# Order of scores against transposes in two attentions, and of row products against weight splits in the query projection

### What is the reference?

```python
# neighborhood attention (16 heads of 64; window plus 16 meta keys)
logits = jnp.concatenate([ln.reshape(B, NA_HEADS, GRID_W, kh * NA_KW), lmeta], axis=-1)
p = jax.nn.softmax(logits, axis=-1).astype(v.dtype)
# differential attention (8 heads, two maps each)
logits = (jnp.einsum('bhsqd,bhskd->bhsqk', q_blk, k).astype(jnp.float32)
          + bias.transpose(2, 0, 1).astype(jnp.float32)[None, :, None])
p = jax.nn.softmax(logits, axis=-1)
a = (p[:, :, 0] - lam * p[:, :, 1]).astype(v.dtype)
return jnp.einsum('bhqk,bhkd->bhqd', a, v)
# expert layer (8 heads, top 16 of 16384 experts per token and head)
q = (ht @ wq).reshape(t, PEER_HEADS, 2, PEER_DK)
sa = jnp.einsum('thd,hnd->thn', q[:, :, 0], keys[0]).astype(jnp.float32)
sb = jnp.einsum('thd,hnd->thn', q[:, :, 1], keys[1]).astype(jnp.float32)
...
eidx = jnp.take_along_axis(cidx, pos, axis=-1)
g = jax.nn.softmax(top, axis=-1).astype(ht.dtype)
a = jax.nn.gelu(jnp.einsum('thkd,td->thk', u_tab[eidx], ht))
return jnp.einsum('thk,thkd->td', g * a, v_tab[eidx])
```

### What does the change do?

In both attentions the scores of two items ahead are issued behind the transposes of the item (and the transpose of its packed remainder), and no longer ahead of them. In the query projection products 0 to 2 of head 0 stand between the two splits of block 2, and every later product stands one place earlier against the splits: the second split of each of the blocks 2 to 5 has one product more in front of it than it had.

```diff
--- before.py
+++ after.py
@@ -676,11 +676,11 @@
         pe.wait_ge(values_copied, 2)
         pe.wait_ge(values_spread, 2)
         for p in range(NA_PAIRS):
-            if p + 2 < NA_PAIRS:
-                scores(p + 2)
             turned(p)
             if p % 4 == 3:
                 rest_of_group(p // 4)
+            if p + 2 < NA_PAIRS:
+                scores(p + 2)
             if p == 8:
                 pe.wait_ge(mq_prob, 1)
                 pe.wait_ge(pair_copied, turn("meta", 0) - 2)
@@ -963,11 +963,11 @@
         pe.wait_ge(values_copied, 4)
         pe.wait_ge(values_spread, 4)
         for n in range(DA_N):
-            if n + 2 < DA_N:
-                scores(n + 2)
             turned(n)
             if n in DA_RESTS:
                 rest_turned(n)
+            if n + 2 < DA_N:
+                scores(n + 2)
             if n:
                 items_end(n - 1)
         items_end(DA_N - 1)
@@ -2318,19 +2318,26 @@
 
             if b == 1:
                 top(0)
-            elif 3 <= b <= 5:
-                dot(0, 4 * b - 10)
-                dot(0, 4 * b - 9)
+            elif b == 2:
+                v.wait_ge(tok_turned, 1)
+                for k in range(3):
+                    dot(0, k)
+            elif b == 3:
+                dot(0, 5)
+                dot(0, 6)
+            elif b == 4:
+                dot(0, 9)
+                dot(0, 10)
+            elif b == 5:
+                dot(0, 13)
+                dot(0, 14)
 
         def after_wq3(b, i, nb):
 
-            if b == 2:
-                v.wait_ge(tok_turned, 1)
-            if 2 <= b <= 5:
-                dot(0, 4 * b - 8)
-                dot(0, 4 * b - 7)
-            if b == 5:
-                dot(0, 14)
+            if b in (2, 3, 4):
+                dot(0, 4 * b - 5)
+                dot(0, 4 * b - 4)
+            elif b == 5:
                 dot(0, 15)
                 top(1)
         walk(v, L["wq3"], dve_split, beside_wq3, after_wq3)
```

### Where does the old version spend its time?

How to read it: one execution, slowest core, us unless ns; L and a number is a source line. 1 busy time by engine, 2 the same in 40 slices (tenths; PEclk the granted TensorE clock), 3 DMA queues, 4 the chain that set the end, 5 groups by cost and what they waited for, 6 DMA issues and landing times.

```text
span 2530.0 us, 37245 instructions
## 1 busy us (share of the span) xinstructions
PE 2192.6 (87%) x13474; PEld 1805.5 (71%) x13474; DVE 1566.9 (62%) x2847; ACT 955.2 (38%) x1715; POOL 755.9 (30%) x732
## 2 busy tenths in 40 slices
PE   7998997999999898899987999776877687887778
PEld 7998977999899795799986999773763233332323
DVE  4545547555865666685467654665676677676664
ACT  4444354444444335344345553533431212121211
POOL 0000028000810370360000000000057777776774
PEclk9999998999899899799987999895888798989999
DMA  5454524555455461365532455340289999999998
GB/s 182 169 171 154 204 101 171 187 169 168 169 205 170 137 227 40 125 218 172 175 112 96 152 190 183 125 150 1 92 308 410 409 409 409 409 410 409 409 408 317
DMA packets 154295, 551.74 MB, mean 218 GB/s; under 512 B 17344, under 2 KB 19904, under 8 KB 153152
## 3 DMA queue, kind: packets, MB, share of 16 engines
q0 software_dynamic: 80640, 293.64, 29.8%
q1 hardware_dynamic: 70512, 244.87, 29.0%
q10 hardware_dynamic: 3024, 11.69, 1.3%
HBM read 549.08 MB, written 1.05 MB: 217 GB/s over the span
## 4 chain that ended last, share of the span: by engine, by line
PE 64%; DVE 13%; DMA 13%; POOL 4%; issue 4%; ACT 2%; ACTq 0%; DVEq 0%
PE psum L429 17%; PE psum L431 17%; PE psum L430 17%; PE psum L1871 6%; DMA dab<-in_peer_u,idxs 3%; DMA space<-in_peer_u,idxs 3%; DMA freed<-in_peer_v,idxs 2%; PE psum L489 2%; DMA raw<-in_peer_v,idxs 2%; DVE wl L387 2%; DVE psum L1358 1%; POOL freed L2475 1%; POOL space L2460 1%; DMA vt<-in_peer_v,idxs 1%; DVE h L1407 1%
## 5 line engine op out<-in xcount | busy, mean ns | idle before, releaser
L387 DVE TENSOR_TENSOR wl<-raw,wh 128x1024 fp32r<-128x1024 f32 (+1 forms) x475 | 609.6, 1288 | 582.3 <-ACT wh L381 580.4
L429 PE MATMUL psum<-xh,wh 128*128 128x272 f32 (+1 forms) x2760 | 816.7, 296 | 79.4 <-DVE xl L1369 72.8
L431 PE MATMUL psum<-xh,wl 128*128 128x272 f32 (+1 forms) x2760 | 808.3, 293 | 0.0
L430 PE MATMUL psum<-xl,wh 128*128 128x272 f32 (+1 forms) x2760 | 807.0, 292 | 0.0
L381 ACT ACTIVATE wh<-raw 128x1024 fp32r<-128x1024 f32 (+1 forms) x475 | 490.8, 1037 | 511.0 <-PE psum L431 498.2
L429 PEld LDWEIGHTS psum<-xh,wh 128*128 128x128 f32 x2760 | 537.4, 195 | 90.3 <-issue 72.0
L430 PEld LDWEIGHTS psum<-xl,wh 128*128 128x128 f32 x2760 | 538.5, 195 | 0.0
L431 PEld LDWEIGHTS psum<-xh,wl 128*128 128x128 f32 x2760 | 538.2, 195 | 0.0
L2460 POOL DMA_INDIRECT space<-in_peer_u,idxs x144 | 138.1, 959 | 769.8 <-DVE idxs L2257 727.7
L1871 PE MATMUL psum<-freed,space 128*128 128x512 f32 x564 | 276.6, 639 | 78.7 <-ACT space L1706 56.2
L1871 PEld LDWEIGHTS psum<-freed,space 128*128 128x128 f32 x564 | 109.9, 202 | 242.1 <-issue 182.1
(11 more groups left out here) (310 smaller groups left out, 2357.0 us busy)
## 6 DMA issues: line engine op xcount, KB each, us to landing
raw<-in_gu SPq DMA_DIRECT2D x176, 512.0 KB, 3.8
raw<-in_dn SPq DMA_DIRECT2D x96, 512.0 KB, 4.2
space<-in_ada POOLq DMA_DIRECT2D x48, 512.0 KB, 4.5
raw<-in_up SPq DMA_DIRECT2D x32, 512.0 KB, 3.7
raw<-in_in SPq DMA_DIRECT2D x30, 512.0 KB, 3.7
raw<-in_dn SPq DMA_DIRECT2D x32, 384.0 KB, 3.2
raw<-in_na_qkv SPq DMA_DIRECT2D x24, 512.0 KB, 3.7
raw<-in_da_qkv SPq DMA_DIRECT2D x24, 512.0 KB, 4.2
```

Source lines behind the costliest of these rows:

```text
L387: v.tensor_tensor(wl[:, n % SLOTS, 0:width], raw[:, n % SLOTS, 0:width], wh[:, n % SLOTS, 0:width].bitcast(F32), ALU.subtract).then_inc(sp ...
L429: pe.matmul(dst, wh[:, s, w_], xh_, start=first, stop=False)
L430: pe.matmul(dst, wh[:, s, w_], xl_, start=False, stop=False)
L431: mm = pe.matmul(dst, wl[:, s, w_], xh_, start=False, stop=last)
```

### How long did it take before?

| | |
|---|---|
| median of 3 runs | 2529.89 us (2527.86 to 2531.85) |
| the profiled execution, its time | 2531.85 us |
| its span | 2530.0 us |
| busy: PE, DVE, ACT, POOL | 2192.6 us (87%), 1566.9 (62%), 955.2 (38%), 755.9 (30%) |
| first attention | about 322 to 367 us |
| second attention | about 957 to 1012 us |
| query projection | about 1814 to 1876 us |
| gathers and weighted sums behind it | to the end, 409 GB/s in the slices |

### Did it help?

New time over old: 1.0157, so slower.

| | before | after |
|---|---|---|
| median, 4 runs each, one chip | 2528.88 us (2525.05 to 2531.85) | 2570.07 us (2559.69 to 2574.15) |
| ratio, 95% interval | | 1.0157 (1.012 to 1.0195) |
| span of the profiled execution | 2530.0 us | 2567.8 us |

The change costs 41 us where 11 were forecast. The two traces place it. A stage is taken here from its first scores to a transpose near its end: in the first attention from L622 to L713 (the transposes of the meta tokens' outputs), in the second from L891 to L979 (the first transposes of its finished outputs).

The account below looks back on a forecast made before the run. The prediction took the second attention as bound by a VectorE-TensorE chain, the first by TensorE, the stage behind the query projection by gathers: 2529.9 + 9.5 + 0.8 + 0.5 = 2540.7 us, between 2532 and 2549 us.

Parts of the forecast that it names:

- The serial loop of the second attention: Second attention: scores behind the wait for the mix make each item a 2.8 us loop against about 1.9; 9.5 us more.
- The clock as a mere tail: Attention, far side: a TensorE that idles more may be granted a lower clock, for 6 us more.
- loses 0.8 us: First attention: TensorE is full, its work the same in either order; the first and last pairs lose about 0.8 us.
- 0.5 us: Query projection: split delayed, TensorE starves, but the gather-bound stage behind starts on head 1's index list, 0.5 us later.

### Why the prediction failed, point by point

**The main cause.** The new order costs TensorE its clock. It leaves TensorE idle in longer pieces, the granted clock falls from 1.00 to 0.50 (2.4 to 1.2 GHz), and both stages then go through matmuls that take some three quarters longer (four score matmuls 1.28 us instead of 0.73). With both attentions in the new order and transposes of the identity added that keep TensorE running while it waits, the kernel took 2545.9 us, and with some of them left out again 2542.5 us, where the change took 2570.1 us; the clock was 1.00 through both attentions, up to the last wait of the second. About 28 of the 41 us are the clock (2570.1 - 2542.5), and about 13 us are the order (2542.5 less 2529.6, the kernel before with the same transposes in its first attention). The kernels with added transposes kept the query projection in its old order; its new order, measured alone, made no measurable difference.

**The serial loop of the second attention: right in mechanism, somewhat small in size.** The prediction said that scores issued behind the wait for the mix make one chain of wait, transposes, scores, logits and mix, 2.8 us an item, 9.5 us in all. At full clock the loop took 2.94 us an item, the transposes holding 0.37 us of it where 0.25 were taken, and the stage took 64.4 us instead of 53.0 us, 11.4 us more. VectorE's wait for scores rose from 8.4 to 19.3 us.

**The clock as a mere tail: wrong, and this is the step that failed.** The prediction took all TensorE durations from rows at full clock, put nothing for a lower clock into its sum, and gave it one sentence, for one attention and for 6 us. In the second attention TensorE first idled 3.63 us in one piece, the clock was then at 0.50 for some 60 us, the loop took 3.73 us a turn there, and the stage 82.0 us: 17.6 us for the clock. The trace of before had shown the danger. In the old order, at 962.40 and 965.14, four score matmuls took 1.18 and 1.11 us instead of 0.73 behind idle times of 1.44 and 1.37 us: the clock fell there too, and came back at 965.9. In the new order it did not come back until 1021.9, and fell again at 1032.1.

**The first attention "loses 0.8 us": right at full clock, wrong by 10 us in fact.** TensorE is full there, and the sum of its work is the same in both orders. With TensorE kept running, the new order took 44.1 us and the old one 43.5 us. But because TensorE is full there, what it loses at half clock lands on the path, and the prediction had looked for idle time only in the steady state. In the first turn the scores of pair 2 moved behind the first exponentials, TensorE idled 2.09 us in one piece, and the clock was at 0.50 for 20 us: 52.9 us instead of 42.5. With this stage alone in the new order the kernel took 2536.8 us, some 9 us above the lower group of the kernel before and below its median of 2542.9 us on the same chip.

**The query projection, "0.5 us": small, as forecast; its sign stays open.** The prediction said that a split put behind three row products comes later, so that TensorE waits, and that this costs little, because the stage behind is started by the index list of head 1. TensorE did wait longer for the split (4.74 us instead of 2.53) in the change. The index list hardly moved: the first gather of head 1 came 44.5 us behind the first of head 0 in the change and 45.35 us with the new projection alone, against 43.9 to 45.2 us in six traces of the old one. Alone, this part made no measurable difference (ratio 0.9994, 0.9958 to 1.0031).

**The base was not one number.** The kernel before has two groups of times, near 2527 and 2544 us, 22 and 27 of 49 runs. The four runs compared with the change all lay in the lower one, and nothing on record makes that more than luck. The two traces of the old order with a long fall of the clock in the first attention (59.4 and 59.5 us instead of 42.5) fit the distance between the groups. Part of the 41 us is thus the fall of a clock that falls in the old order in about half of the executions too, and against the upper group the change costs some 26 us (2570.1 - 2544). With only the first attention in the new order the kernel showed no difference from the kernel before over both its groups (ratio 0.9995, 0.9965 to 1.0025); with only the second one it was slower (1.0106, 1.0072 to 1.014). Sixteen and four transposes ahead of the first two pairs of the old order removed the upper group: ten runs within 2524.4 and 2535.0 us.

The Trainium skill, "TensorE: Matmul & The Clock Gate", section "What's actually happening", says that the throttled state is the default and that activity releases it. The fall agrees with this rule, since it follows idle time here: 2.09 us in the first attention of the change and 3.63 us in the second. The return does not, as far as the rows can tell: TensorE is shown as busy 10.00 of 10 us while the clock stays at 0.50, for some 38 us in one execution of the old order. The measurement decides.

### What carries over to other kernels?

In a pipeline where TensorE alternates with another engine, look at the first turns and at the longest single piece in which TensorE idles, and not only at its busy share; whatever independent matmuls exist belong inside that wait, and where there are none, a few that nobody reads gave back 24 to 28 us of what the change had cost here. A stage that fills TensorE loses most for each microsecond at the lower clock, because its own durations are the path: the first attention lost 9 us in 20 (52.9 - 44.1), the second 17.6 us in some 60. Run the kernel before often enough to see whether its times form one group, and read the granted clock by stage, before a difference of one or two per cent is put down to the order of instructions.

### What did the runs show of the hardware?

- The granted clock of one stage can differ between executions of the same instructions. The first attention in its old order ran at 1.00 throughout (42.5 us, kernel before) or at 0.50 for some 38 us (59.4 and 59.5 us, in two kernels that are changed only behind this stage), with the same single idle times ahead of it, 0.94, 0.33 and 0.28 us.
- Once down, the clock did not rise soon, although the profile shows TensorE as busy 10.00 of 10 us. In the first attention it rose after some 20 us in both traces of the new order, and after some 38 us in both traces of the old one in which it fell. Why the new order, which by its times falls nearly always (nine of ten runs), rises sooner was not tried and stays open.
- Work that nobody reads, put into the waits, made times shorter and steadier. The new order took 2545.9 us with it instead of 2570.1 us, with 3 us between the fastest and the slowest of ten runs; the kernel before lay within 11 us in ten runs with it, and within 22 us in 19 runs without it on the same chip.
